# Hybrid S5 and sparse-attention layer on 8 cores: compressed keys copied straight from PSUM, residual rows turned on TensorE, compressed softmax inside the score loop, tile places and early order changed

**Profile.** How to read it: one execution, slowest core, us unless ns; L and a number is a source line. 1 busy time by engine, 2 the same in 40 slices (tenths; PEclk the granted TensorE clock), 3 DMA queues, 4 the chain that set the end, 5 groups by cost and what they waited for, 6 DMA issues and landing times.

```text
span 348.3 us, 5689 instructions; the slowest of 8 cores (342.6 to 348.3 us)
## 1 busy us (share of the span) xinstructions
PE 332.2 (95%) x2309; PEld 217.8 (63%) x2309; DVE 172.8 (50%) x418; ACT 121.6 (35%) x231; POOL 25.6 (7%) x28
## 2 busy tenths in 40 slices
PE   6699999999999999999999999999999999999973
PEld 3477887665587785998568865745546533345631
DVE  3686699589782999573476733322410400000004
ACT  3657912543144113464378822304122020110200
POOL 3640000000000000000045400000000000000000
PEclk9989999999999999999999999999999999999998
DMA  7995085556874999999999999999999999999960
GB/s 204 309 325 194 9 294 183 181 182 215 235 215 125 283 274 313 322 337 342 342 310 317 342 352 319 330 340 327 339 332 310 323 338 320 329 326 327 344 246 32
DMA packets 28776, 96.53 MB, mean 277 GB/s; under 512 B 3254, under 2 KB 4918, under 8 KB 28622
## 3 DMA queue, kind: packets, MB, share of 16 engines
q1 hardware_dynamic: 26912, 92.93, 82.4%
q10 hardware_dynamic: 1838, 3.24, 3.2%
HBM read 93.93 MB, written 0.26 MB: 270 GB/s over the span
## 4 chain that ended last, share of the span: by engine, by line
PE 74%; DMA 14%; DVE 5%; ACT 3%; ACTq 2%; SPq 1%; issue 1%; POOL 0%
PE bank L1140 67%; DMA slot<-w_fout 5%; DMA Xc<-kvcT 5%; PE bank L1168 4%; DMA slot<-w_u 4%; ACTq L500 2%; PE bank L1302 1%; PE bank L1189 1%; DVE bnst L700 1%; DVE wlo L694 1%; ACT VA L392 1%; PE bank L1291 1%; DVE Tc L694 0%; ACT hF L417 0%; DVE Sr L998 0%
## 5 line engine op out<-in xcount | busy, mean ns | idle before, releaser
L1140 PE MATMUL bank<-slot,aT 128*64 128x256 f32 (+2 forms) x416 | 68.6, 481 | 0.0
L1140 PEld LDWEIGHTS bank<-slot,aT 128*64 128x64 f32 x416 | 28.6, 137 | 33.2 <-issue 26.2
L400 ACT ACTIVATE whi<-slot 128x1024 fp32r<-128x1024 f32 x16 | 16.9, 1056 | 45.4 <-PE bank L1140 41.9
L1140 PE MATMUL bank<-whi,hHi 128*128 128x512 f32 x64 | 22.1, 409 | 4.1 <-ACT whi L400 2.8
L1140 PE MATMUL bank<-hHi,whi 128*128 128x512 f32 x64 | 25.7, 401 | 0.0
L1140 PE MATMUL bank<-hLo,whi 128*128 128x512 f32 x64 | 25.0, 391 | 0.0
L1140 PE MATMUL bank<-hHi,wlo 128*128 128x512 f32 x64 | 24.9, 390 | 0.0
L694 DVE TENSOR_TENSOR wlo<-slot,whi 128x1024 fp32r<-128x1024 f32 x13 | 16.9, 1304 | 14.9 <-ACT whi L400 14.7
L1140 PE MATMUL bank<-slot,hown 128*64 128x512 f32 (+1 forms) x128 | 23.9, 506 | 0.0
L1140 PE MATMUL bank<-slot,sT 128*64 128x256 f32 x176 | 20.9, 383 | 2.7 <-DMA slot<-w_fout 2.7
L681 POOL TENSOR_SCALAR Sr<-Sr,winv,gates 128x512 f32<-128x512 f32 x16 | 12.3, 768 | 152.0 <-DVE winv L1005 151.8
(11 more groups left out here) (260 smaller groups left out, 550.5 us busy)
## 6 DMA issues: line engine op xcount, KB each, us to landing
slot<-w_fin SPq DMA_DIRECT2D x32, 512.0 KB, 18.7
slot<-w_fout SPq DMA_DIRECT2D x22, 512.0 KB, 19.1
slot<-w_finb SPq DMA_DIRECT2D x16, 384.0 KB, 16.6
slot<-w_gms SPq DMA_DIRECT2D x8, 512.0 KB, 13.8
slot<-w_q SPq DMA_DIRECT2D x8, 512.0 KB, 5.5
slot<-w_gmn SPq DMA_DIRECT2D x8, 512.0 KB, 10.6
slot<-w_w SPq DMA_DIRECT2D x8, 512.0 KB, 10.5
slot<-w_nsa SPq DMA_DIRECT2D x8, 512.0 KB, 18.5
```

The source lines that it names most:

```text
L400: act.activation(whi[WHI_OF[c]][:, :], slot[SLOT_OF[tile]][:, :], ACT.Copy).then_inc(w_hi_ready, 1)
L1140: return pe.matmul(o, w, a, start=start, stop=stop)
```

**Old kernel.**

| what | value |
|---|---|
| time, median of 3 runs | 349.61 us |
| the profiled execution | 350.14 us |
| its span (slowest core, core 1) | 348.3 us |
| spans of the 8 cores | 342.6 to 348.3 us |
| granted TensorE clock, mean of core 1 | 0.991 |
| the same, 10 to 20 us and 20 to 30 us | 0.91, 0.92 |
| TensorE, VectorE, ScalarE, GpSimd busy | 332.2, 172.8, 121.6, 25.6 us |
| bytes moved | 96.53 MB |
| longest idle time of TensorE in the first stage | 2.3 us, released by ScalarE's `whi`, 15.5 to 17.8 us |

**Task.**

```python
h = _layer_norm(x, ln_emb_g, ln_emb_b)
z = h @ w_in[l]
u, q, kv_c, kv_s, kv_w, g_nsa, g_mix = jnp.split(z, cuts, axis=-1)
y_ssm = _s5_branch(u, ...)      # 32 groups, complex state of 64, scan over tokens, GLU
y_nsa = _nsa_branch(q, kv_c, kv_s, kv_w, g_nsa, cmp_pos, cmp_w1, cmp_b1, cmp_w2, nsa_w_out)
gate_ssm, gate_nsa = jnp.split(jax.nn.sigmoid(g_mix), 2, axis=-1)
mixed = (gate_ssm * y_ssm + gate_nsa * y_nsa) @ w_out[l]
h = _layer_norm(DEEPNORM_ALPHA * h + mixed, ln1_g[l], ln1_b[l])
h = _layer_norm(DEEPNORM_ALPHA * h + _memory_cross_attention(h, mem, w_q, w_kv, w_o), ln2_g[l], ln2_b[l])
h = _layer_norm(DEEPNORM_ALPHA * h + _swiglu(h, ffn_w_in[l], ffn_w_out[l]), ln3_g[l], ln3_b[l])

# in _nsa_branch, the compressed part
blocks = blocks + cmp_pos       # 31 blocks of 32 tokens, 16 apart
hid = gelu(einsum('zbnhf,zfe->zbnhe', flat, cmp_w1) + cmp_b1)
comp = einsum('zbnhe,zed->zbnhd', hid, cmp_w2)
p_cmp = _masked_softmax(s, dist >= 0)
```

**Change tried.**

- Early stage: one of three 512-column products on `cold` stays at the start, and the two 256-column ones between the first products over `w_u` go. ScalarE takes `stream_block(1)` ahead of `split(2)` and `split(3)`.
- `Xc[0]` is written by ScalarE out of PSUM, four copies for each `kvc` tile, at another offset; `kvcT`, the eight transfers and their waits go. VectorE's two memsets of `hidK` and `hidV` move behind `w1`.
- `hres` is no longer loaded and normalised: TensorE turns the own tokens' normalised stream `hown` into bank 4 with eight products by the identity, and ScalarE copies it out. The norm rows, the first LayerNorm and its two small products go.
- The end of the compressed softmax (`compressed_weights`) and its turning products (`turn_blocks`) are taken in the score loop at steps 2 and 4; `yT` comes ahead of the rest of it; the compressed values enter the PSUM sums with each second head pair.
- Places: 140, 144 and 148 take a tile from the last `k` tile on, 112 becomes free later, 116 is not used there any more, and 152, 172 and 180 follow the last score instead of the fifth `nsa` tile.

```diff
@@ -86,27 +86,30 @@
 STATES_BUILT, STATES_IN, BLOCKS_SCORED, HALF_SCORED = (used(*_tile) + 0.5 for _tile in (("k", 3), ("q", 7), ("gmn", 7), ("sso", 3)))
+ALL_SCORED = HALF_SCORED + 0.25
...
     (STATES_BUILT, used("xo", 7), O_SLOTS[:1]),
+    (used("k", 3), used("gmn", 7), (140,)),
+    (used("k", 3), used("w1", 3), (144, 148)),
...
     (used("w1", 0), EVERY, (28,)),
-    (used("w1", 0), used("xq", 7), (112,)),
-    (used("w1", 0), used("gmn", 7), (116,)),
+    (used("w1", 7), used("xq", 7), (112,)),
...
     (HALF_SCORED, EVERY, (168, 176)),
-    (used("nsa", 4), EVERY, (136, 152, 172, 180)),
+    (ALL_SCORED, EVERY, (152, 172, 180)),
+    (used("nsa", 4), EVERY, (136,)),
@@ -153,7 +156,7 @@
 WHI_OF = (0, 1, 2, 3, 4, 5, *(c % 2 for c in range(6, 16)))
-LN_BANKS = (1, 1, 5, 2)
+LN_BANKS = (None, 1, 5, 2)
@@ -241,13 +244,12 @@
-    kvcT = at("kvcT", [P, 4, T], 112)
...
     kS = at("kS", [P, 4, 2, T], 168, F32R)
-    Xc = [at(f"Xc{o}", [P, 2, NKV, 8, 32], at_) for o, at_ in enumerate((136, 80))]
+    Xc = [at(f"Xc{o}", [P, 2, NKV, 8, 32], at_) for o, at_ in enumerate((112, 80))]
@@ -374,6 +375,8 @@
                     sp_.wait_ge(score_done, 8)
+                elif SLOTS[r] in (152, 172, 180) and FREED_BY[c] == used("sso", 3):
+                    sp_.wait_ge(score_done, UNITS)
@@ -437,9 +440,9 @@
             window_norm(1)
+            stream_block(1)
...
             split(3)
-            stream_block(1)
@@ -462,8 +465,12 @@
                 act.wait_ge(w_used, used("kvc", t))
-                copy(kvcT[:, t, :].rearrange("p (b q n) -> p b q n", b=4, q=4),
-                     bank[t % 2][:, :].rearrange("p (b n q) -> p b q n", b=4, q=4)).then_inc(kvc_ready, 1)
+                for e in range(2):
+                    for odd in range(2):
+                        last = copy(Xc[0][64 * odd:64 * odd + 64, t // 2, 2 * (t % 2) + e, :, :].rearrange("p (b q) n -> p b q n", b=2),
+                                    bank[t % 2][64 * e:64 * e + 64, 256 * odd:256 * odd + 256].rearrange(
+                                        "p (b n q) -> p b q n", b=2, q=4))
+                last.then_inc(kvc_ready, 1)
@@ -490,17 +497,8 @@
                     "p (g n) -> p g n", g=8)).then_inc(h_loaded, 1)
-            act.wait_ge(kvc_ready, 4)
-            act.wait_ge(wst_ready, 8)
-            for zz in range(2):
-                for e in range(2):
-                    src = kvcT[64 * e:64 * e + 64, 2 * zz:2 * zz + 2, :]
-                    dst = Xc[0][:, zz, e:NKV:2, :, :].rearrange("p h i n -> p h (i n)")
-                    for odd in range(2):
-                        act.dma_start(dst[64 * odd:64 * odd + 64], src[:, :, 256 * odd:256 * odd + 256]).then_inc(xc_landed, 16)
...
             split(15)
-            act.wait_ge(xc_landed, 8 * 16)
@@ -538,6 +536,8 @@
             act.activation(gate_ssm[:, :], gate_ssm[:, :], ACT.Sigmoid).then_inc(mix_gates_ready, 1)
+            act.wait_ge(h0_turned, 9)
+            copy(hres[:, :], bank[4][:, :]).then_inc(hres_ready, 2)
@@ -548,9 +548,6 @@
-            act.dma_start(hres[:, :], I["xp"]).then_inc(rows_landed[0], 16)
-            act.wait_ge(y_done, 2)
-            act.dma_start(norm_rows[:, :, :], I["lnrows"]).then_inc(rows_landed[0], 16)
@@ -583,11 +580,9 @@
                     window_part(0)
-                if s == UNITS:
-                    deviation(0)
             act.wait_ge(turned, UNITS)
-            act.dma_start(late_rows[:, :], I["late_rows"]).then_inc(rows_landed[1], 16)
-            act.dma_start(row_sel[:, :], I["row_sel"]).then_inc(rows_landed[1], 16)
+            act.dma_start(late_rows[:, :], I["late_rows"]).then_inc(rows_landed, 16)
+            act.dma_start(row_sel[:, :], I["row_sel"]).then_inc(rows_landed, 16)
@@ -872,7 +867,6 @@
                 dve.wait_ge(scan_done, 1)
-                dve.wait_ge(xc_landed, 8 * 16)
@@ -913,12 +907,9 @@
             dve.wait_ge(s_done, 4)
+            dve.wait_ge(kvc_ready, 4)
...
             positions(1)
-
-            dve.wait_ge(wst_ready, 8)
-            dve.memset(hidK[:, :, :, NCMP:32], 0.0)
-            dve.memset(hidV[:, :, :, :, NCMP:32], 0.0).then_inc(cmp_ready, 1)
@@ -942,8 +933,9 @@
                        ALU.subtract).then_inc(klo_ready, 1)
-            dve.wait_ge(xc_landed, 8 * 16)
             dve.wait_ge(w_used, used("w1", 7))
+            dve.memset(hidK[:, :, :, NCMP:32], 0.0)
+            dve.memset(hidV[:, :, :, :, NCMP:32], 0.0).then_inc(cmp_ready, 1)
@@ -969,19 +961,22 @@
             link(dve.tensor_reduce(cmax[:, :], Tc[:, :, :], AX.X, ALU.max))
+            dve.wait_ge(y_turned, 2)
+            tt(yT[:, :, :].rearrange("p (e j) t -> p j e t", e=2), gT[:, :, :].rearrange("p (e j) t -> p j e t", e=2),
+               bank[6][:, 0:4 * OWN].rearrange("p (j e t) -> p j e t", j=2, e=2), ALU.mult).then_inc(yT_ready, 1)
...
             tt(Tc[:, :, :], Tc[:, :, :], over_blocks(ctab[:, CT["slope"]]), ALU.mult).then_inc(tc_ready, 1)
-            dve.wait_ge(y_turned, 2)
-            tt(yT[:, :, :].rearrange("p (e j) t -> p j e t", e=2), gT[:, :, :].rearrange("p (e j) t -> p j e t", e=2),
-               bank[6][:, 0:4 * OWN].rearrange("p (j e t) -> p j e t", j=2, e=2), ALU.mult).then_inc(yT_ready, 1)
-            dve.wait_ge(pc_ready, 1)
-            link(dve.tensor_reduce(wcmp[:, :], Tc[:, :, :], AX.X, ALU.add))
-            link(dve.tensor_scalar(wcmp[:, :], wcmp[:, :], 1e-30, None, ALU.max))
-            link(dve.reciprocal(wcmp[:, :], wcmp[:, :]))
-            dve.wait_ge(gates_ready, 1)
-            link(tt(wcmp[:, :], wcmp[:, :], gates[:, :, 0], ALU.mult))
-            tt(Tc[:, :, :], Tc[:, :, :], over_blocks(wcmp[:, :]), ALU.mult).then_inc(tc_ready, 1)
+            def compressed_weights():
+
+                dve.wait_ge(pc_ready, 1)
+                link(dve.tensor_reduce(wcmp[:, :], Tc[:, :, :], AX.X, ALU.add))
+                link(dve.tensor_scalar(wcmp[:, :], wcmp[:, :], 1e-30, None, ALU.max))
+                link(dve.reciprocal(wcmp[:, :], wcmp[:, :]))
+                dve.wait_ge(gates_ready, 1)
+                link(tt(wcmp[:, :], wcmp[:, :], gates[:, :, 0], ALU.mult))
+                tt(Tc[:, :, :], Tc[:, :, :], over_blocks(wcmp[:, :]), ALU.mult).then_inc(tc_ready, 1)
+
@@ -1048,23 +1036,21 @@
                     row_max(s)
-                if s == 2:
+                if s == 4:
...
                     normalizer(s - 1)
+                if s == 2:
+                    compressed_weights()
...
                     branch_sum(0)
-                elif s == 15:
-                    dve.wait_ge(rows_landed[0], 32)
-                    moments_of(hres[:, :])
-
-            layer_norm(0, hres[:, :])
+
@@ -1207,9 +1193,6 @@
                         pe.wait_ge(hhi_ready, 2 * a + k // 4 + 1)
-                    if a == 0 and k == 2:
-                        for _ in range(2):
-                            mm(bank[7][:, 0:256], cold[:, 0:P], cold[:, 0:256], True, True)
@@ -1242,8 +1225,7 @@
             pe.wait_ge(dve_step, 1)
-            for _ in range(3):
-                mm(bank[7][:, :], cold[:, 0:P], cold[:, :], True, True)
+            mm(bank[7][:, :], cold[:, 0:P], cold[:, :], True, True)
@@ -1395,6 +1377,11 @@
+            for k in (0, 4, 1, 5, 2, 6, 3, 7):
+                e, c = k // 4, P * (k % 4)
+                last = mm(bank[4][64 * e:64 * e + 64, c:c + P], own(k), ident, True, True)
+            last.then_inc(h0_turned, 1)
+
@@ -1438,18 +1425,21 @@
             pe.wait_ge(yT_ready, 1)
+            pe.wait_ge(hres_ready, 2)
...
-            pe.wait_ge(tc_ready, 2)
-            for k in range(2):
-                last = pe.transpose(bank[7][:, P * k:P * k + P],
-                                    Tc[:, 4 * k:4 * k + 4, :].rearrange("p m n -> p (m n)"), ident)
-            last.then_inc(cturned, 1)
+            def turn_blocks():
+
+                pe.wait_ge(tc_ready, 2)
+                for k in range(2):
+                    last = pe.transpose(bank[7][:, P * k:P * k + P],
+                                        Tc[:, 4 * k:4 * k + 4, :].rearrange("p m n -> p (m n)"), ident)
+                last.then_inc(cturned, 1)
...
                 b = bank[LN_BANKS[n]]
-                pe.wait_ge(ln_local, n + 1)
+                pe.wait_ge(ln_local, n)
@@ -1471,24 +1461,28 @@
                 o = [bank[PV_BANKS[m // 4]][64 * br:64 * br + 64, c:c + P] for br in range(2)]
+                if m == 1:
+                    pe.wait_ge(ptc_ready, 1)
+                if m % 2:
+                    mm(bank[PV_BANKS[m // 4]][0:64, c - P:c], Vbd[:, m // 2, m % 4 - 1, :], PTc[:, m // 4, :], False, True)
+                    mm(o[1], Vbd[:, m // 2, m % 4, :], PTc[:, m // 4, :], True, False)
...
                         v = 256 * br + HD * (m // 2)
-                        last = mm(o[br], VA[:, kt, v:v + HD], PTr[(2 * m + br) % SRING][:, kt, :], kt == 0, br == 1 and kt == 3)
-                if m == 0:
-                    pe.wait_ge(ptc_ready, 1)
```

(42 more changed lines are left out.)

**Effect.** Change in run time: +0.39%.

| | changed | before | ratio, 95% interval |
|---|---|---|---|
| time, median of 20 runs each | 351.18 us | 349.58 us | 1.0039 [1.0021, 1.0057] |
| the profiled execution | 350.54 us | 350.14 us | |
| its span (core 1 in both) | 348.7 us | 348.3 us | |
| spans of the 8 cores | 345.8 to 348.7 us | 342.6 to 348.3 us | |
| bytes moved | 94.69 MB | 96.53 MB | |

The medians of the table are over all 20 runs, of which 7 (changed) and 3 (before) were 6 to 11% slower, with some cores at a lower granted clock; the ratio and every time from here on leave such runs out, and the two medians are then 350.79 and 349.45 us.

A forecast was written before the change was run, and what follows sets the result against it. TensorE's products and, from about 113 us, saturated transfers were taken as the bound. Terms -2.7 - 1 - 0.7 - 0.3 + 0.7 = -4.0 us, taken as -4.6 for the slower cores: 345.0 us, range 341.5 to 348.3.

The forecast's parts named there:

- the first stage's wait for the third weight tile: First stage: TensorE's 2.3 us wait on the third weight tile stays, since the tile's landing sets it.
- some tenths of gain: Early part: TensorE gains some tenths where block 2 was late, 0.3 us in the sum.
- 2.7 us of waits on `w_fout`: At the end: TensorE's wait on `w_fout` tiles, 2.7 us, is won back as the weight stream runs ahead.
- 1 us of slower pacing: At the `w_fout` products: TensorE also wins back perhaps 1 us of slower pacing.
- The lead of the weight stream: Whole load stream: 1.75 MB fewer transfers (5.5 us) and earlier tiles (4.8 us) put it up to 10 us ahead.
- 4.8 us for three tiles loaded earlier: After the last `k` tile, load share 0.34: three freed places move 1.57 million bytes out of the saturated part, 4.8 us.
- The reason given for the late last tile: At the end, 321 to 341 us: TensorE frees the last slot too late for the transfers; a `w_fout` tile lands 19.1 us after issue.
- The slower kernel that the forecast named: Lower clock for some microseconds without unread products, scores stalled by compressed softmax's VectorE chain, little back at the end: 351.5 us.
- Putting `yT` forward: Around the compressed softmax: the `yT` product now stands ahead of the softmax work, gaining its 0.7 us wait.
- The turning products for `hres`: Eight added TensorE products that turn the own tokens for `hres` cost 0.5 to 0.9 us.

**Why the prediction was wrong.**

**Two steps of the forecast failed.** It left the first stage's wait for the third weight tile as it was, apart from some tenths of gain, and put the end at 3.7 us of gain (2.7 us of waits on `w_fout` and 1 us of slower pacing). In the mean of the eight cores the two traces give this: the first `kvc` product starts 2.6 us later (43.29 for 40.69 us), from there to the first `w_fout` product it takes 275.2 instead of 275.7 us, and from there to the end of the span 28.85 instead of 29.45 us. So 2.6 us were lost at the start, 0.6 us won in the middle and 0.6 us at the end: 1.4 us slower, as the ratio of 1.0039 has it (1.4 us of 349.58). Of the distance to the forecast the lost start makes 2.6 us and the missing gain at the end 3.1 us.

**Main cause of the slower time: ScalarE's new order in the first stage.** The forecast said that TensorE's wait for the third weight tile stays, "since its landing sets it", and read that from the slowest core alone. There it was so: 4.25 us from the turning of block 1 to the product over that tile before, 4.42 us now. But in four of the eight cores the tile had landed in time and its product came 1.8 us after the turning. With `stream_block(1)` ahead of `split(2)`, ScalarE has 1.5 us of `hF` and 1.15 us of `hHi` to do before it splits the tile, and the distance is 4.42 us in every core. The products after it need that tile, so the next stage starts 2.6 us later. Two kernels that differ in this order alone, both with the old unread products, took 351.80 us with the new order and 349.48 us with the old one on the same chip: 2.3 us, the ratios to the kernel before being 0.9994 [0.9976, 1.0011] and 0.9918 [0.9889, 0.9946]. Nothing later absorbs the delay: from the first `kvc` product to the first `w_fout` product every one of the seven traces of changed kernels takes 275.2 us in the mean of its cores, whatever the first stage did. That ScalarE takes its instructions strictly in order is also what the Trainium skill states (Perfetto Trace Analysis, Tensor Engine Instruction: ScalarE, VectorE and GpSimd are "strict FIFO"); the trace agrees, as the split starts at 17.64 us in core 3, where the same tile's split had started at 15.02 us.

**The lead of the weight stream: the bytes were right, the rest was not.** The bytes fell by 1.84 MB, 5.6 us at 330 GB/s. The forecast added 4.8 us for three tiles loaded earlier, in the stretch where the transfers are a third busy. That lead never came about: the three places come free when TensorE has used the last `k` tile, and that is what the queue, and with it the idle transfers, waits for. The changed kernel without the three places had moved the same bytes as with them, within 0.1 MB, at 113, 150 and 195 us, and took 351.98 us against 351.96 us.

Of the lead from the missing bytes the forecast expected 3.7 us at the end. But loads can run ahead only as far as free tile places reach. In the kernel before and in the changed one alike the queue issues 21 of the 32 `w_fin` tiles by 250 us; the 22nd needs a place that comes free only when TensorE has used the first `xv` tile. The queue's longest wait for TensorE grew from 11.1 to 14.4 us (core 1):

```profile
SPq L382 <- PE bank L1140: 16.2, 9, 11.1
```

```profile
SPq L385 <- PE bank L1126: 23.0, 10, 14.4
```

The first line is the kernel before, the second the changed one, both between 240 and 275 us. Before, the queued tiles just bridged that wait (shares of 0.92 to 1.02); now they run out, and the share between 256 and 272 us falls from 0.99 to 0.74 in the mean of the cores: 0.26 * 16 = 4.2 us of idle transfers. Between 195 and 230 us it is 0.95, another 0.05 * 35 = 1.8 us. The two together are 6.0 us, about as much as the missing bytes had freed. After the stop, 23.6 MB remain in both kernels (11 * 0.524 + 16 * 0.393 + 22 * 0.524), and they start when TensorE frees the `xv` tile: at 262.28 us before and, since the first stage is late, at 264.39 us in the changed kernel. From that restart to the landing of the last tile it takes, in the mean of the cores, 76.9 us before and 76.2 to 77.3 us in the six traces of changed kernels that have issued 21 tiles by then. With one place more, 22 tiles were out ahead of the stop, the share between 256 and 272 us was 0.91 instead of 0.79, and it took 75.7 us. So the cap is shown; what lifting it would gain in time is not: that kernel took 348.58 us against 349.48 us without the place, with ratios whose intervals overlap (0.9900 [0.9861, 0.9939] and 0.9918 [0.9889, 0.9946]).

**The size of the gain at the end is uncertain.** From the first `w_fout` product to the last landing it took 21.6 us before and 21.0 us changed in the traces beside the result, a gain of 0.6 us; in another call 24.8 and 22.1 us, a gain of 2.7 us, because the kernel before waited 3.92 us there and not 1.82. The traced execution of the kernel before took 353.75 us there, 2.05 us above its median, so part of the 2.7 us may be that execution's own. The times alone say that the distance of the two kernels differs by call: the same change measured 1.0039 [1.0021, 1.0057] in one and 0.9988 [0.9966, 1.0009] in another, and with the order undone 0.9922 [0.9896, 0.9948] in a third. Against the 2.3 us of the order the rest of the change gave back about 1 us in the first (1.4 us lost) and 2.4 us in the second (351.96 for 352.08 us). Whether it is the chip that makes this difference was not tried. The 2.7 us of wait in the forecast were core 1's, where the mean of the cores was 1.82; the slower cores, it said, had more of it to lose, yet it fell to 1.6 us in core 1 and to 1.35 us in the mean.

**The reason given for the late last tile was wrong too.** The forecast said that TensorE frees its place too late. The last `w_fout` tile goes into the place of a `w_fin` tile that TensorE has used by 303 us, while its issue comes at 322.43 us (core 1 of the changed kernel; 301 and 321.54 us before). The queue issues in order, and each `w_fout` issue takes 1.2 us in the median and up to 4.3 us, and lands 18 to 19 us later. The 22 issues come 1.4 us apart in the mean and the landings 1.6 us apart, so the queue there goes about at the pace of the transfers; what makes an issue long was not tried.

**The slower kernel that the forecast named came out at its time by luck.** Its 351.5 us for a case with the lower clock, stalled scores and little from the end is 0.3 us from the 351.18 us measured, but the first stage lost its time to the order and not to the clock. With one product at the start instead of three, the first eight turning products took 1.94 us in every core, and with three 1.06 to 1.07 us in seven cores and 1.62 us in one. Yet with the order undone the kernel took 349.71 us without the unread products and 349.48 us with them, and with the new order 351.80 us with them. Little from the end was right.

**The small terms.** Putting `yT` forward did remove its 0.7 us, but VectorE's end of the compressed softmax, now inside the loop, cost 0.9 us:

```profile
178.65 0.40 DVE L973 TENSOR_REDUCE wcmp<-Tc 128x8 f32<-128x256 f32 x1
...
180.10 0.42 DVE L689 TENSOR_TENSOR Tc<-Tc,wcmp 128x256 f32<-128x256 f32 x1
180.44 0.74 DVE L993 CUSTOM_DVE_ANT_0 Sr<-ctab,bank 128x512 f32<-128x512 f32 x1
```

Those 1.9 us (178.65 to 180.52) delay the next maxima and `PTc`, and TensorE waits 0.2 us for `Tc` and 0.7 us for `PTc`. From the first product over `kcS` to the third turning in the loop it takes 11.07 us and took 11.05 us. The turning products for `hres`, put at 0.5 to 0.9 us, cost 0.93 us:

```profile
166.18 1.09 PE L1126 MATMUL bank<-ctab,hown 128*64 128x128 f32 x16
167.11 1.07 PE L1126 MATMUL bank<-slot,hown 128*64 128x24 f32 x32
```

What the forecast did not have is a gain in the loop itself: from that third turning to the `nsa` products after the loop TensorE needs 20.29 us (182.65 to 202.94) instead of 21.32 us (179.45 to 200.77). The compressed values of two head pairs now go side by side, 0.44 us for four products where it was 0.38 us for two; first the kernel before, then the changed one:

```profile
180.91 0.38 PE L1140 MATMUL bank<-PTc,Vbd 128*64 128x128 f32 x2
```

```profile
186.23 0.44 PE L1126 MATMUL bank<-PTc,Vbd 128*64 128x128 f32 x4
```

That this makes the whole microsecond was not tried alone.

**What to carry to other kernels.**

An engine that works in order has one place for each piece of work. Before putting a piece ahead of a wait, look at all cores: where the wait has already ended, the piece costs its full length. Fewer or earlier bytes help only as far as there is room to hold them; find the stop of the queue (its longest wait for the consumer) and count what is still to load after it, since in this kernel that sum and not the lead set the last landing. And a place fills a hole in the transfers only if it comes free before the hole ends: look up what the queue waits for there.

**What was not expected of the hardware.**

The first turning products take either 1.06 or 1.94 us for the same eight instructions. With one unread product of 512 columns ahead of them it was 1.94 us in all cores of each such kernel; with three it was 1.06 or 1.07 us in 29 of 40 cores and 1.56 to 1.94 us in the others. The granted clock in the table by stretch stands at 1.00, the level of 2.4 GHz, in both, so that column does not show this loss. The same kernel before took 349.45, 351.80 and 352.08 us in three calls, a spread of 0.75%, more than the effect of the change.
